# New call orders for the engines of a fused ConvMixer block: LayerNorm chain, convolution taps and output tiles reordered, eleven GpSimd additions turned into VectorE taps

## The chip, the cores and the metric

One core of a Trainium2 chip runs the whole kernel. The metric is the device time in microseconds (us) of one launch. TensorE is called PE in the views, VectorE is DVE, ScalarE is ACT, GpSimd is POOL and SyncE, which issues the transfers, is SP.

## The reference, cut to what matters

```
h = rmsnorm(x, norm_mix_g)                      # x: 1024 tokens x 1024 channels, float32
a_val, a_gate, b_in = split(h @ w_in)           # 512 | 512 | 512 channels
h = a_val * sigmoid(a_gate)
h = causal_dwconv(h, conv_a_w, conv_a_b)        # depthwise over tokens, 31 taps, 512 channels
ya = silu(layernorm(h, ln_a_g, ln_a_b))         # over the 512 channels of a token
yb = pool(b_in)                                 # 4 groups of 128 channels: trailing means over
                                                # 2, 4, 8, 16 tokens minus the token, then pool_w, scale
x = x + concat([ya, yb]) @ w_out
h = rmsnorm(x, norm_ffn_g)
gate, val = split(h @ w_up)                     # 2816 | 2816
x = x + (silu(causal_dwconv(gate, 3 taps)) * val) @ w_down
out = rmsnorm(x, norm_final_g)
```

## The kernel before

Every float32 matrix product is made of three passes over a high and a low part of each operand (ScalarE rounds to the high part, VectorE or GpSimd subtracts to get the low part). The 1024 tokens are held as 8 tiles of 128 (`m`); for the convolution and the pooling the layout is channels by tokens, 4 channel tiles `j` and two halves `h` of 512 tokens.

There is no scheduler. Each engine runs a list of calls written out by hand, and semaphores with counts hold the engines together. So whatever stands behind a waiting call on its engine waits too. The calls that matter here:

- **TensorE.** `in_part(n, h)` is one half of input-projection tile n. `ln_tokens(h, b)` transposes the convolved channels of a half to token rows (8 transposes), once all four `join(j, h)` are done. `in_head` and `in_tail` are the last piece of the input projection; their work covers the LayerNorm chain. `ln_back(h, b)` transposes back (its pieces go as ScalarE's `ln_z(h, i)` arrive). `pool_product(n)` is the linear map of a pool group and needs `diff_lo(n)`. `out(m, r)` multiplies token tile m with row pair r of w_out: r = 0 needs `ya_lo(h, 0)` and `ya_lo(h, 1)`, r = 1 needs `ya_lo(h, 2)` and `ya_lo(h, 3)`, r = 2 and 3 need `yb_lo`, and each needs its weight unit (6 + r) split by `unit_lo`. `t2(m)` transposes for the next layer.
- **VectorE.** A `tap(j, h)` multiplies a shifted half tile by a per-channel weight and adds it to a sum in PSUM slot3. `join(j, h)` adds GpSimd's sum to it; the sums of the four j share slot3, so the next tile's taps wait for the join. `make_u(j)` forms a_val times the sigmoid. `unit_lo(q, t)` is the low part of a weight half. `pool_difference(g)` turns a windowed sum into mean minus token (three instructions). `ln_stat`, `ln_aggr`, `ln_shift` are the LayerNorm statistics. `diff_lo`, `ya_lo`, `yb_lo` give the low parts that TensorE waits for, `x1(m)` adds the residual, `t2_lo` splits the transposed tile.
- **GpSimd.** `add(j, h, s)` adds the product of tap s (made by ScalarE's `product(j, h, s)` in a ring of 8 buffers) to its own sum. `window(g, b)` is a doubling step of the pooled sum of group g. `window(2, 1)` waits until `pool_difference(3)` is through, `window(1, 0)` until `pool_difference(2)` is, because they write into the same buffer.
- **ScalarE.** `half_hi(q, t)` is the high part of a weight half, `pool_tokens(g)` copies the pool channels out of PSUM, `diff_hi(n)` rounds a pool difference, `ln_std` is a square root, `ln_z` normalises, `ln_silu` applies SiLU and then rounds with a second instruction. Square root and SiLU use different function tables; a table load is an instruction of its own in the list (ACT_TABLE_LOAD). `sqrt_table()` runs a dummy square root so that the load happens there.

`LIGHT[j, h]` is the number of the first tap that VectorE takes: steps 1 to LIGHT - 1 are made by the product and add pair, the others up to 30 are VectorE's.

Of the kernel before, what the change touches and what calls it, by code (L numbers as in the profile page):

```python
# [2795 lines left out]
```

## Time and profile before

| | |
|---|---|
| median of 3 runs | 906.7 us (906.36 to 908.3) |
| profiled execution: its own time, its span | 907.15 us, 905.4 us |
| mean granted TensorE clock | 0.995 of full speed |
| TensorE busy | 887.9 us, 98% of the span |
| VectorE busy | 704.9 us, 78% |
| GpSimd busy | 674.9 us, 75% |
| ScalarE busy | 419.4 us, 46% |

The busy shares are means over a long, regular channel-pair loop (from about 280 us on) and the part in front of it. In a kernel whose TensorE is busy for 98% of the span, a change can win or lose time only where TensorE waits, or where its clock is not at full speed; so the waits of TensorE and the clock by stretch are read first, and then the engine that ends such a wait. A time in a timeline row is counted from the start of the span.

### The profile page before, as it was taken

How to read it: one execution, taken by the hardware profiler on the slowest of the kernel's cores; microseconds unless marked ns; L12 is line 12 of the kernel's file. 1: busy time of each engine (PE TensorE's matmuls, PEld its weight loads, DVE VectorE, ACT ScalarE, POOL GpSimd, SP SyncE). 2: the span in 40 equal slices, each digit the busy share in tenths (PEclk: the TensorE clock that was granted, in tenths of full speed). 3: DMA queues.
4: the chain of work that ended last, by engine and by line, in shares of the span. 5: the costliest groups of instructions: out<-in, count | busy, mean ns of one | idle time of the engine just before them, and what ended most of it. 6: DMA issues, size and time to landing. Idle time of an engine off the chain costs nothing.

```text
span 905.4 us, 11223 instructions
## 1 busy us (share of the span) xinstructions
PE 887.9 (98%) x4004; PEld 734.6 (81%) x4004; DVE 704.9 (78%) x760; ACT 419.4 (46%) x643; POOL 674.9 (75%) x506
## 2 busy tenths in 40 slices
PE   7999999999999999999999999999999999999997
PEld 6888887788888888888888888888888888888875
DVE  6799999997697895876858768587685876867668
ACT  8666656763564542433424434243342433424336
POOL 3679998682179896977959779597795977959822
PEclk9999999899999999999999999999999999999999
DMA  9221011151001112111121211212112021120114
GB/s 295 96 92 47 1 47 47 48 163 47 1 10 38 58 39 90 47 59 47 44 84 40 67 47 35 93 35 71 39 44 93 20 84 37 47 93 12 35 70 186
DMA packets 63285, 57.73 MB, mean 64 GB/s; under 512 B 2202, under 2 KB 56190, under 8 KB 63230
## 3 DMA queue, kind: packets, MB, share of 16 engines
q1 hardware_dynamic: 63230, 57.01, 19.8%
q8 instruction: 32, 0.52, 0.2%
q14 instruction: 23, 0.19, 0.1%
HBM read 52.81 MB, written 4.19 MB: 63 GB/s over the span
## 4 chain that ended last, share of the span: by engine, by line
PE 85%; DVE 9%; issue 2%; ACT 2%; DMA 1%; SPq 0%; POOL 0%; DVEq 0%; ACTq 0%; POOLq 0%
PE slot L2342 83%; DVE slot L1685 3%; DVE w_lo L1650 1%; PE slot L2374 1%; DMA x_sb<-in_x 1%; DVE act_lo L1779 1%; DVE tokens L1726 0%; ACT junk L984 0%; DVE act_lo L1785 0%; DVE slot L1980 0%; DVE bn L1737 0%; DVE act_lo L1760 0%; PE slot L2628 0%; ACT act_hi L993 0%; DVE conv L1696 0%
## 5 line engine op out<-in xcount | busy, mean ns | idle before, releaser
L771 POOL TENSOR_TENSOR ring<-raw,ring 128x512 fp32r<-128x512 f32 x200 | 275.4, 1397 | 106.0 <-ACT ring L1184 105.9
L1184 ACT ACTIVATE ring<-raw 128x512 fp32r<-128x512 f32 x204 | 121.0, 624 | 219.4 <-POOL raw L794 93.2
L2342 PE MATMUL slot<-act_hi,ring 128*128 128x512 f32 x680 | 219.8, 389 | 0.0
L1994 DVE TENSOR_TENSOR x_sb<-x_sb,slot 128x1024 f32<-128x1024 f32 x140 | 169.2, 1215 | 60.9 <-PE slot L2342 55.7
L2342 PE MATMUL slot<-sums,ring 128*128 128x512 f32 x780 | 186.9, 389 | 0.0
L2342 PEld LDWEIGHTS slot<-sums,ring 128*128 128x128 f32 x780 | 146.4, 188 | 30.4
L2342 PEld LDWEIGHTS slot<-act_hi,ring 128*128 128x128 f32 x680 | 127.6, 188 | 26.5
L733 POOL TENSOR_TENSOR conv<-conv,prod 128x512 f32<-128x512 f32 (+9 forms) x89 | 121.7, 1389 | 21.4 <-ACT prod L1099 14.6
L2342 PE MATMUL slot<-act_lo,ring 128*128 128x512 f32 x340 | 132.3, 389 | 0.0
L794 POOL TENSOR_TENSOR raw<-raw 128x512 f32<-128x512 f32 x88 | 121.6, 1382 | 13.1 <-POOL ring L771 3.4
L1685 DVE SCALAR_TENSOR_TENSOR slot<-x_sb,chan_head,slot 128x512 f32<-128x512 f32 (+16 forms) x143 | 102.0, 740 | 2.7
L2342 PE MATMUL slot<-ring,s_hi 128*128 128x512 f32 x320 | 98.7, 390 | 0.5 <-DVE x_sb L1994 0.5
L2342 PE MATMUL slot<-act_hi,w_hi 128*128 128x512 f32 x192 | 75.3, 392 | 0.0
L2342 PE MATMUL slot<-act_hi,w_lo 128*128 128x512 f32 x192 | 74.8, 390 | 0.0
L2342 PE MATMUL slot<-act_lo,w_hi 128*128 128x512 f32 x192 | 74.7, 389 | 0.0
L2342 PEld LDWEIGHTS slot<-act_lo,ring 128*128 128x128 f32 x340 | 63.8, 188 | 13.2
L2342 PEld LDWEIGHTS slot<-ring,s_hi 128*128 128x128 f32 x320 | 59.9, 188 | 13.5 <-POOL ring L771 0.9
L1099 ACT ACTIVATE prod<-x_sb,chan_head 128x512 f32<-128x512 f32 (+9 forms) x89 | 58.4, 712 | 25.8 <-POOL conv L733 24.3
L2342 PE MATMUL slot<-ring,s 128*128 128x512 f32 x160 | 62.3, 389 | 0.0
L2342 PE MATMUL slot<-ring,odd_hi 128*128 128x512 f32 x192 | 59.1, 389 | 0.0
L1882 DVE TENSOR_TENSOR slot<-u_sum,slot 128x512 f32<-128x512 f32 x21 | 14.6, 695 | 53.0 <-PE slot L2342 53.0
L2342 PE MATMUL slot<-w_hi,act_hi 128*128 128x512 f32 x128 | 52.0, 406 | 3.6 <-DVE act_lo L1760 3.3
(204 smaller groups left out, 1462.9 us busy)
## 6 DMA issues: line engine op xcount, KB each, us to landing
raw<-in_w_up SPq DMA_DIRECT2D x44, 256.0 KB, 2.9
raw<-in_w_up SPq DMA_DIRECT2D x22, 512.0 KB, 3.8
raw<-in_w_down SPq DMA_DIRECT2D x22, 512.0 KB, 3.2
x_sb<-in_x SPq DMA_DIRECT2D x12, 512.0 KB, 6.7
raw<-in_w_in SPq DMA_DIRECT2D x4, 1024.0 KB, 5.2
raw<-in_w_out SPq DMA_DIRECT2D x4, 1024.0 KB, 4.8
out<-raw SPq DMA_DIRECT2D x5, 512.0 KB, 2.6
raw<-in_w_in SPq DMA_DIRECT2D x4, 512.0 KB, 9.0
```

The costliest lines, as they stand in the source:

```text
L733: nc.gpsimd.tensor_tensor(dst, dst, prod[:, (n - 1) % RING, (s if h == 0 else 0):HALF], ALU.add).then_inc(light_step, 1)
L771: nc.gpsimd.tensor_tensor(block_at(n, 1), block_raw(n), block_at(n, 0).bitcast(F32), ALU.subtract).then_inc(block_lo, 1)
L794: nc.gpsimd.tensor_tensor(factor_raw(f, k), factor_raw(f, a), factor_raw(f, b), ALU.subtract).then_inc(factor_done, 1)
L1099: nc.scalar.activation(prod[:, (n - 1) % RING, a - h * HALF:HALF], u[:, j, a - s:(h + 1) * HALF - s], ACT.Copy, scale=chan_col(j, TAPS - 1 ...
L1184: nc.scalar.activation(block_at(n, 0), block_raw(n), ACT.Copy).then_inc(block_hi, 1)
L1650: nc.vector.tensor_tensor(half_of(w_lo[s][:, :], columns, t), half_of(raw[:, q % 2, :], columns, t), half_of(w_hi[s][:, :].bitcast(F32), c ...
L1685: op = nc.vector.scalar_tensor_tensor(dst, u[:, j, a - s:e - s], tap, dst, ALU.mult, ALU.add)
L1779: nc.vector.tensor_tensor(act_lo[:, CT + g, :], tokens[:, g, :], act_hi[:, CT + g, :].bitcast(F32), ALU.subtract).then_inc(act_lo_done, 1)
L1882: nc.vector.tensor_tensor(x7, u2_buf(f), x7, ALU.add).then_inc(sum_step, 1)
L1994: nc.vector.tensor_tensor(dst, dst, slot[part_slot(i, p)][:, :].rearrange("p (a n) -> p a n", a=2), ALU.add).then_inc(part_added, 1)
L2342: mm = nc.tensor.matmul(out_ap, st[s], mv[v], start=first and s == v == 0, stop=last and s == 1, skip_group_check=onto)
L2374: mm = nc.tensor.transpose(slot_of(n)[:, k * P:(k + 1) * P], tmp[:, m % 2, k * P:(k + 1) * P], ident[:, :])
```

## The change

The numbers of taps that GpSimd takes (`LIGHT`) go from 5, 20, 11, 12, 11, 14, 10, 14 to 5, 20, 8, 11, 9, 15, 7, 11 for tiles (0,0), (0,1), (1,0), (1,1), (2,0), (2,1), (3,0), (3,1). The call lists of all engines up to the channel-pair loop are set anew; the loop and what follows it stay. The numbers of the other calls stay the same. The core of the diff (the tables that repeat the lists, and most of the second half's order, are cut):

```diff
-        LIGHT = {(0, 0): 5, (0, 1): 20, (1, 0): 11, (2, 0): 11, (1, 1): 12, (3, 0): 10, (2, 1): 14, (3, 1): 14}
+        LIGHT = {(0, 0): 5, (0, 1): 20, (1, 0): 8, (1, 1): 11, (2, 0): 9, (2, 1): 15, (3, 0): 7, (3, 1): 11}
...
@@ GpSimd
+            add(1, 1, 6)
             window(3, 0)
-            add(3, 0, 4)
+            add(2, 1, 2)
             add(1, 1, 7)
+            window(3, 1)
+            adds(3, 0, 2, 5)
+            add(3, 1, 1)
+            add(1, 1, 8)
             add(3, 0, 5)
-            window(3, 1)
+            add(3, 1, 2)
+            window(3, 2)
+            add(1, 1, 9)
+            window(3, 3)
             add(3, 0, 6)
...
@@ ScalarE
-            half_hi(7, 1)
-            sqrt_table()
             diff_hi(0)
             ln_std(0, 0)
+            half_hi(7, 1)
+            ln_std(0, 1)
             ln_z(0, 0)
-            ln_std(0, 1)
             ln_z(0, 1)
             ln_z(0, 2)
+            half_hi(8, 0)
             ln_z(0, 3)
             pool_tokens(0)
+            diff_hi(1)
             ln_silu(0, 0)
             ln_silu(0, 1)
-            diff_hi(1)
             pool_output(0)
...
@@ VectorE
+            join(3, 0)
             unit_lo(6, 1)
-            tap(1, 1)
             pool_difference(3)
-            taps((3, 0, 3))
-            join(3, 0)
-            taps((3, 1, 2))
-            unit_lo(7, 0)
             ln_stat(0, 0)
             ln_stat(0, 1)
+            ln_stat(0, 2)
             ln_aggr(0, 0)
-            ln_stat(0, 2)
+            ln_stat(0, 3)
+            tap(1, 1)
+            ln_aggr(0, 1)
             ln_shift(0, 0)
-            ln_stat(0, 3)
-            ln_aggr(0, 1)
             tap(3, 1)
             ln_shift(0, 1)
+            unit_lo(7, 0)
+            unit_lo(7, 1)
+            pool_difference(2)
             diff_lo(0)
-            unit_lo(7, 1)
             tap(1, 1)
-            pool_difference(2)
+            taps((3, 1, 2))
+            diff_lo(1)
             ya_lo(0, 0)
             ya_lo(0, 1)
...
@@ TensorE
+            in_part(10, 0)
             in_part(9, 0)
-            in_part(10, 0)
...
             ln_back(0, 0)
+            pool_product(0)
             ln_back(0, 1)
-            pool_product(0)
             out(0, 0)
```

VectorE, before, around the last join of the first half: from `pool_difference(3)` to the first `ln_aggr`. The conv row is `join(3, 0)`, w_lo is `unit_lo`, the edge row and the two tokens rows are `pool_difference`, bn is `ln_stat`, and slot3 rows are taps.

```order
L1724 TENSOR_TENSOR edge<-tmp,inv_count 128x15
L1726 SCALAR_TENSOR_TENSOR tokens<-tmp,tokens 128x1009
L1730 TENSOR_TENSOR tokens<-edge,tokens 128x15
L1685 SCALAR_TENSOR_TENSOR slot3<-x_sb,chan_head,slot3 128x484
L1685 SCALAR_TENSOR_TENSOR slot3<-x_sb,chan_head,slot3 128x483
L1685 SCALAR_TENSOR_TENSOR slot3<-x_sb,chan_head,slot3 128x482
L1696 TENSOR_TENSOR conv<-slot3,conv 128x502
L1682 TENSOR_SCALAR slot3<-x_sb,chan_head 128x512
L1685 SCALAR_TENSOR_TENSOR slot3<-x_sb,chan_head,slot3 128x512
L1650 TENSOR_TENSOR w_lo1<-raw,w_hi1 128x1024
L1737 BN_STATS bn<-slot1 128x6 x2
L1745 BN_AGGR mean_var<-bn 128x2 x2
```

The same place of VectorE's list in the change:

```order
L1670 SCALAR_TENSOR_TENSOR slot3<-x_sb,chan_head,slot3 128x483
L1670 SCALAR_TENSOR_TENSOR slot3<-x_sb,chan_head,slot3 128x482
L1681 TENSOR_TENSOR conv<-slot3,conv 128x505
L1635 TENSOR_TENSOR w_lo0<-raw,w_hi0 128x1024
L1709 TENSOR_TENSOR edge<-tmp,inv_count 128x15
L1711 SCALAR_TENSOR_TENSOR tokens<-tmp,tokens 128x1009
L1715 TENSOR_TENSOR tokens<-edge,tokens 128x15
L1722 BN_STATS bn<-slot1 128x6 x2
L1722 BN_STATS bn<-slot2 128x6
L1730 BN_AGGR mean_var<-bn 128x2 x2
```

`pool_difference(3)` and a weight half have moved from in front of the join to between the join and the statistics; two taps and the weight half w_lo1 that stood there have gone behind the statistics.

ScalarE, before, over the LayerNorm of the first half. tokens is `pool_tokens`, act_hi<-tokens is `diff_hi`, std is `ln_std`, conv is `ln_z`, w_hi is `half_hi`, and the slot and act_hi<-slot pair is `ln_silu`.

```order
L1010 ACTIVATE w_hi1<-raw 128x1024
L1108 ACT_TABLE_LOAD
L1108 ACTIVATE warm_ln<-eps 128x1
L1145 ACTIVATE act_hi<-tokens 128x1024
L1114 ACTIVATE std<-mean_var,eps 128x2
L1122 ACTIVATE conv<-slot1,shift,rstd 128x512
L1114 ACTIVATE std<-mean_var,eps 128x2
L1122 ACTIVATE conv<-slot1,shift,rstd 128x512
L1122 ACTIVATE conv<-slot2,shift,rstd 128x512 x2
L1059 ACTIVATE tokens<-slot0 128x1024
L1131 ACT_TABLE_LOAD
L1131 ACTIVATE slot1<-slot1,chan_rest 128x512
```

And in the change:

```order
L1133 ACTIVATE act_hi<-tokens 128x1024
L1102 ACT_TABLE_LOAD
L1102 ACTIVATE std<-mean_var,eps 128x2
L998 ACTIVATE w_hi1<-raw 128x1024
L1102 ACTIVATE std<-mean_var,eps 128x2
L1110 ACTIVATE conv<-slot1,shift,rstd 128x512 x2
L1110 ACTIVATE conv<-slot2,shift,rstd 128x512
L998 ACTIVATE w_hi2<-raw 128x1024
L1110 ACTIVATE conv<-slot2,shift,rstd 128x512
L1047 ACTIVATE tokens<-slot0 128x1024
L1133 ACTIVATE act_hi<-tokens 128x1024
L1119 ACT_TABLE_LOAD
```

The table load has moved from in front of `diff_hi(0)` to behind it, and two weight halves and `diff_hi(1)` now stand between the first square root and the first SiLU.

## Rows read from the trace of the kernel before

**Rows 1.** Waits of PE (us in total, times, longest).

```profile
PE slot L2342 <- DVE act_lo L1760: 3.3, 1, 3.3
...
PE slot L2342 <- DVE act_lo L1785: 0.3, 1, 0.3
```

**Rows 2.** Stretches: PE, PEld, DVE, ACT, POOL busy; granted clock, DMA share, GB/s.

```profile
153.80:160.60 6.80, 3.53 (x23) 2.67 (x21) 6.80 (x9) 6.71 (x10) 3.65 (x3) 0.91 0.27 81
160.60:166.40 5.80, 5.74 (x14) 4.34 (x15) 5.80 (x7) 3.92 (x6) 5.72 (x6) 0.51 0.23 91
...
184.00:213.60 29.60, 29.29 (x138) 24.38 (x139) 28.93 (x40) 14.19 (x22) 24.67 (x19) 1.00 0.42 119
```

**Rows 3.** Timeline of PE: start us, us, engine, instruction [idle before, releaser].

```profile
146.60 1.91 PE L2450 MATMUL slot<-ident,conv 128*128 128x128 f32 x16
...
153.81 2.16 PE L2462 MATMUL slot<-ident,conv 128*128 128x128 f32 x16
...
160.66 0.76 PE L2342 MATMUL slot<-w_hi,act_hi 128*128 128x512 f32 x1 [3.30 <-DVE act_lo L1760]
```

**Rows 4.** Two pieces of the chain that ended last: start, us, what.

```profile
32.47 76.22 PE slot L2342 x336
...
213.62 0.87 PE slot L2450 x8
```

**Rows 5.** Timeline of DVE, 88 to 146 us, same columns.

```profile
88.01 1.23 DVE L1712 TENSOR_TENSOR x_sb<-slot,tmp 128x1024 f32<-128x1024 f32 x1 [0.90 <-ACT tmp L1053]
...
109.77 1.22 DVE L1712 TENSOR_TENSOR x_sb<-slot,tmp 128x1024 f32<-128x1024 f32 x1 [0.93 <-ACT tmp L1053]
...
133.80 1.22 DVE L1650 TENSOR_TENSOR w_lo<-raw,w_hi 128x1024 fp32r<-128x1024 f32 x1
...
140.18 0.74 DVE L1724 TENSOR_TENSOR edge<-tmp,inv_count 128x15 f32<-128x15 f32 x1
...
143.15 2.23 DVE L1685 SCALAR_TENSOR_TENSOR slot<-x_sb,chan_head,slot 128x484 f32<-128x484 f32 x3
145.41 0.68 DVE L1696 TENSOR_TENSOR conv<-slot,conv 128x502 f32<-128x502 f32 x1
```

**Rows 6.** Timeline of POOL: twenty additions, then the first window step.

```profile
93.03 26.60 POOL L733 TENSOR_TENSOR conv<-conv,prod 128x511 f32<-128x511 f32 x20 [0.25 <-ACT conv L1079]
120.70 1.89 POOL L719 TENSOR_TENSOR tmp<-tokens 128x1023 f32<-128x1023 f32 x1 [1.07 <-ACT tokens L1059]
```

**Rows 7.** Timeline of DVE, 148 to 161 us.

```profile
148.82 1.29 DVE L1737 BATCH_NORM_STATS2 bn<-slot 128x6 f32<-128x512 f32 x2
...
155.13 2.30 DVE L1650 TENSOR_TENSOR w_lo<-raw,w_hi 128x1024 fp32r<-128x1024 f32 x1
...
158.01 0.15 DVE L1724 TENSOR_TENSOR edge<-tmp,inv_count 128x7 f32<-128x7 f32 x1
...
159.29 1.27 DVE L1760 TENSOR_TENSOR act_lo<-slot,act_hi 128x512 fp32r<-128x512 f32 x2
```

**Rows 8.** Timeline of ACT, 144 to 160 us.

```profile
144.33 1.05 ACT L1010 ACTIVATE w_hi<-raw 128x1024 fp32r<-128x1024 f32 x1
145.40 1.28 ACT L1108 ACT_TABLE_LOAD   x1
...
149.24 1.06 ACT L1145 ACTIVATE act_hi<-tokens 128x1024 fp32r<-128x1024 f32 x1 [2.34 <-PE slot L2342]
...
152.40 2.20 ACT L1122 ACTIVATE conv<-slot,shift,rstd 128x512 f32<-128x512 f32 x3
...
155.55 1.28 ACT L1131 ACT_TABLE_LOAD   x1
...
158.90 0.60 ACT L1134 ACTIVATE act_hi<-slot 128x512 fp32r<-128x512 f32 x1
```

**Rows 9.** Timeline of DVE: twelve taps, then the last two joins.

```profile
202.26 8.52 DVE L1685 SCALAR_TENSOR_TENSOR slot<-x_sb,chan_head,slot 128x512 f32<-128x512 f32 x12
210.82 1.29 DVE L1696 TENSOR_TENSOR conv<-slot,conv 128x512 f32<-128x512 f32 x2
```

More of the change, by code:

```diff
@@ L1355, in _ @@
             product(0, 1, 17)
+            first_tap(1, 1)
+            half_hi(4, 1)
             product(1, 0, 3)
-            half_hi(4, 1)
-            product(1, 0, 4)
-            product(1, 0, 7)
-            products(1, 0, 5, 7)
-            products(0, 1, 18, 20)
-            first_tap(1, 1)
-            product(1, 0, 8)
-            gate_sigmoid(2)
-            product(1, 0, 9)
-            product(1, 1, 2)
+            product(0, 1, 18)
+            half_hi(5, 0)
+            product(0, 1, 19)
@@ L1374, in _ @@
-            product(2, 0, 2)
-            product(1, 1, 3)
-            product(2, 0, 5)
+            product(2, 0, 6)
+            product(1, 1, 4)
+            product(1, 1, 3)
+            product(2, 0, 3)
+            product(2, 0, 5)
+            product(2, 0, 4)
+            product(1, 1, 6)
+            gate_sigmoid(3)
+            half_hi(5, 1)
             product(2, 0, 7)
-            product(2, 1, 1)
-            first_tap(2, 1)
+            half_hi(6, 0)
+            product(2, 1, 2)
@@ L1380, in _ @@
+            product(1, 1, 5)
             product(2, 0, 8)
-            product(2, 0, 6)
-            products(1, 1, 5, 7)
-            product(2, 0, 10)
-            product(1, 1, 4)
-            gate_sigmoid(3)
-            product(2, 0, 9)
-            product(3, 0, 2)
-            product(3, 0, 1)
             first_tap(3, 0)
             product(3, 0, 3)
-            half_hi(5, 1)
+            half_hi(6, 1)
+            product(3, 0, 1)
+            product(1, 1, 7)
+            pool_tokens(3)
@@ L1392, in _ @@
+            product(3, 0, 5)
+            pool_tokens_half()
+            product(1, 1, 9)
+            product(3, 0, 2)
             product(3, 0, 4)
-            half_hi(6, 0)
-            pool_tokens(3)
             first_tap(3, 1)
-            product(1, 1, 7)
+            product(3, 1, 2)
+            product(1, 1, 8)
             product(3, 1, 1)
-            product(3, 0, 7)
-            product(3, 0, 5)
-            products(1, 1, 8, 10)
             product(3, 0, 6)
             product(3, 1, 3)
-            pool_tokens_half()
@@ L1476, in _ @@
             s3_high(4)
+            high(0, B11)
             s1_high(4)
-            high(0, B11)
-            s4_high(4)
             t2_std(5)
@@ L1484, in _ @@
             high(0, T1)
-            s2_high(4)
+            s4_high(4)
             a22_high(5)
@@ L1490, in _ @@
             t2_std(6)
-            high(0, T3)
+            s2_high(4)
             a22_high(6)
@@ L1494, in _ @@
             s1_high(6)
+            high(0, T3)
+            sqrt_table()
+            s3_high(6)
             s2_high(5)
-            s3_high(6)
             p1_copy(0)
@@ L2031, in _ @@
             unit_lo(3, 1)
-            taps((0, 0, 2))
+            taps((0, 0, 7))
             taps((0, 1, 2))
-            taps((0, 0, 5))
-            tap(0, 1)
             tap(0, 0)
-            taps((0, 1, 2))
+            taps((0, 1, 3))
             tap(0, 0)
@@ L2041, in _ @@
             taps((0, 1, 2))
-            taps((1, 0, 6))
+            taps((1, 0, 5))
             unit_lo(4, 0)
-            tap(1, 0)
             tap(0, 1)
             unit_lo(4, 1)
-            taps((1, 0, 9))
+            taps((1, 0, 13))
             make_u(2)
+            taps((1, 0, 2))
+            join(0, 1)
             tap(1, 0)
-            join(0, 1)
-            tap(1, 1)
-            tap(1, 0)
-            taps((1, 1, 2))
-            tap(1, 0)
-            taps((1, 1, 2))
-            tap(1, 0)
+            taps((1, 1, 3))
+            taps((1, 0, 2), (1, 1, 2))
             join(1, 0)
@@ L2059, in _ @@
             unit_lo(5, 0)
-            taps((2, 0, 5))
+            taps((2, 0, 3))
             tap(1, 1)
@@ L2063, in _ @@
             taps((1, 1, 2))
+            taps((2, 0, 2))
+            tap(1, 1)
+            taps((2, 0, 3))
+            make_u(3)
             tap(2, 0)
@@ L2066, in _ @@
             tap(2, 0)
-            make_u(3)
-            taps((2, 0, 7))
+            unit_lo(5, 1)
+            taps((2, 0, 3))
             tap(1, 1)
-            taps((2, 0, 2))
+            taps((2, 0, 5))
+            join(2, 0)
+            taps((1, 1, 2), (3, 0, 2))
+            taps((3, 0, 3))
             tap(1, 1)
-            join(2, 0)
-            taps((3, 0, 3))
-            unit_lo(5, 1)
+            taps((3, 0, 4))
+            tap(1, 1)
+            tap(3, 0)
+            unit_lo(6, 0)
             tap(3, 0)
@@ L2114, in _ @@
             yb_lo(1)
+            tap(3, 1)
             diff_lo(2)
@@ L2119, in _ @@
             diff_lo(3)
-            tap(3, 1)
             yb_lo(2)
+            join(1, 1)
+            tap(2, 1)
             unit_lo(9, 0)
-            join(1, 1)
+            taps((3, 1, 2))
+            tap(2, 1)
+            yb_lo(3)
             tap(3, 1)
             unit_lo(9, 1)
-            yb_lo(3)
-            tap(2, 1)
-            taps((3, 1, 2))
-            tap(2, 1)
-            taps((3, 1, 2))
+            taps((2, 1, 2), (3, 1, 2))
+            tap(3, 1)
             taps((2, 1, 2))
             x1(0)
-            taps((2, 1, 2))
-            x1(1)
             tap(2, 1)
             tap(3, 1)
+            taps((2, 1, 2))
+            tap(3, 1)
+            x1(1)
             norm_apply(FFN, 0)
+            tap(3, 1)
+            norm_apply(FFN, 1)
+            taps((3, 1, 2), (2, 1, 2))
+            t2_lo(0)
+            taps((3, 1, 2), (2, 1, 2))
             tap(2, 1)
-            norm_apply(FFN, 1)
-            taps((2, 1, 3))
-            t2_lo(0)
+            x1(2)
+            taps((3, 1, 2), (2, 1, 2))
             tap(3, 1)
-            taps((2, 1, 2))
-            taps((3, 1, 2))
-            taps((2, 1, 2))
-            taps((3, 1, 2))
-            tap(2, 1)
-            tap(3, 1)
-            tap(2, 1)
             join(2, 1)
@@ L2677, in _ @@
             out(1, 0)
+            out(0, 1)
+            pool_product(2)
             out(1, 1)
-            pool_product(2)
-            out(0, 1)
             out(1, 2)
@@ L2706, in _ @@
             out(4, 1)
+            out(5, 1)
+            t2(3)
             out(5, 0)
-            t2(3)
-            out(5, 1)
             t2(4)
```

179 lines of the change are left out of this document (75 added, 104 removed), and 45 rows, old and new, of tables (ADDS, HI_PIECES, LO_PIECES, PE_ORDER).

## The prediction

> **What bounds the kernel now.** The profile has TensorE busy for 98% of the span, so I read its waits first. In front of the channel-pair loop, behind the opening 30 us, which the change leaves alone, there is one large wait: 3.3 us for the low part of ya, and 0.3 us for that of yb [rows 1]. The timeline places the large one: the transposes back (`ln_back`) start at 153.81, and `out(0, 0)` starts at 160.66 after 3.30 us of idling [rows 3]. Then the clock by stretch: from 160.6 to 166.4 it is granted at 0.51, the lower level of 1.2 GHz, after TensorE had been idle for half of the stretch before [rows 2]. Fourteen matmuls take 5.74 us there, 0.41 us each, against 76.22 / 336 = 0.227 us at 2.4 GHz [rows 2, 4]; those at half rate, 0.427 us apart, cost some 13 x 0.20 = 2.7 us. So this place costs 3.3 + 2.7 = 6.0 us, and with the 0.3 us it is all that an order of this part can win. Elsewhere TensorE goes without a gap, and whatever makes its next input late by more than its slack is paid in full.
>
> What ends the 3.3 us wait is one chain: `join(3, 0)` on VectorE at 145.41 [rows 5], `ln_tokens` on TensorE from 146.60 [rows 3], the statistics from 148.82 [rows 7], square roots and `ln_z` on ScalarE, table load at 155.55, two SiLU pairs to 159.5 [rows 8], and `ya_lo` from 159.29 to 160.56 [rows 7]. VectorE and ScalarE are both full over it (6.80 and 6.71 of 6.80 us from 153.8 to 160.6 [rows 2]), so what is put into the chain on either one lengthens it.
>
> **The taps.** Eleven additions leave GpSimd (26.60 / 20 = 1.33 us each [rows 6], 14.6 us) and eleven taps come to VectorE (8.52 / 12 = 0.71 us each [rows 9], 7.8 us); ScalarE loses eleven products. GpSimd's relief buys nothing by itself: its first window step waits for ScalarE's copy of pool tokens, at 120.70 [rows 6], which comes out of TensorE's order. It gets there after 46 additions in place of 53, waits there, and then has four more additions than before between that step and `window(3, 3)`, 5.3 us: its last addition for tile (3,0) ends at about 143 to 146.
>
> Eight of the eleven taps are in the first half. Counted through the list, `make_u(2)` stands two taps later than before, 1.4 us, of which 0.90 us of idling covers part [rows 5]: +0.5. `make_u(3)` stands two more taps later, +1.4, less its 0.93 us of idling [rows 5]: 110.8 in place of 109.77, +1.0. From there to `join(3, 0)` there are 42 taps in place of 37 (+3.6), two weight halves in place of three (-1.2 [rows 5]), and `pool_difference(3)` has gone (143.15 - 140.18 = 3.0 [rows 5]): -0.6. The join starts at 145.41 + 0.4 = about 145.9, ends at 146.5, and TensorE's `ln_tokens` keeps its start near 146.6. This part costs 0 to 1 us; I take none.
>
> **The LayerNorm chain.** Between the join and the first `ln_stat` stand a weight half (1.2 us clean [rows 5], 2.3 at most [rows 7]) and `pool_difference(3)` (159.29 - 158.01 = 1.3 clean [rows 7], 3.0 at most). GpSimd is held at `window(2, 1)` meanwhile, so I stay near the clean ends: 146.5 + 1.5 + 1.5 = 149.6, bounds 149.0 and 151.8.
>
> From 149.6 on ScalarE's list, which is serial: `diff_hi(0)` needs that pool difference, 1.0; table load 1.3, now behind it; first root 0.3; `half_hi(7, 1)` 1.0; second root 0.3; three `ln_z` at 0.7, 2.1; `half_hi(8, 0)` 1.0; the fourth `ln_z` 0.7; `pool_tokens(0)` 1.0 [rows 8]. Sum 8.7: 158.3. `diff_hi(1)` now stands in front of the SiLUs and needs `pool_difference(2)`, which VectorE reaches behind four statistics, the aggregates, two taps and the shifts (5.0 us), two weight halves (2.4 to 3.5) and its own 1.3: 149.6 + 9.2 = 158.8. Then 1.0 for it, 1.3 for the table load, 2.6 for two SiLU pairs (156.85 is where the load of 155.55 ends, 159.5 where the second pair does [rows 8]), 0.7 for `ya_lo`: 164.4. On VectorE itself `diff_lo(0)`, three taps, `diff_lo(1)` and the two `ya_lo` behind 158.8 give 1.2 + 2.1 + 1.2 to 2.0 + 1.2 = 164.5 to 165.3. I take 165.0 for the start of `out(0, 0)`: **+4.3 us**, with bounds 163.4 (join early enough, no wait for a port) and 168.
>
> TensorE has little to fill that with. `in_tail` ends at 153.8 as before; `ln_back(0, 0)` ends with the fourth `ln_z` at about 157.3, `pool_product(0)` waits for `diff_lo(0)` near 160. They lie in the idle time. They may also leave TensorE at 2.4 GHz when `out(0, 0)` starts: 0 to 2.7 us back.
>
> The Trainium skill ("ScalarE: Activation LUTs", "What ACT_TABLE_LOAD costs") puts a switch at 2.66 us, a load of 1283 ns and a drain of 1380 ns. The trace agrees on the load and not on the drain: 1.28 us at 155.55, in the slot straight behind the copy before it. By that section's figure the sum would be 1.4 us larger.
>
> **Up to the second join.** Before, VectorE needs 212.1 - 160.5 = 51.6 us from `ya_lo(0, 1)` to the end of `join(3, 1)` [rows 7, 9], and TensorE starts `ln_tokens(1, 0)` at 213.62 [rows 4], 1.5 us later. After, between the same two calls: one tap more (+0.7), `diff_lo(1)` moved ahead (-1.4), `x1(2)` moved in (+1.2): +0.5. Its `yb_lo(1)` waits for `pool_product(1)`, behind the late `out(0, 0)`: 0 to 1.5. So the join ends at 164.9 + 52.1 = 217.0 to 218.5. TensorE does the same calls: 165.0 + 52.96 - 0.3 = 217.7, less what the clock gives back. Both say about 218.0: **+4.4 us** in all. The clock's gift is worth little, since VectorE is just as late. ScalarE and GpSimd have eleven pairs less to do by then and their last addition fits, about 214.
>
> **The rest.** The second LayerNorm has three `out` calls between its transposes, as much as before, and one call of slack; the moved `sqrt_table()` finds its table loaded; `s4_high(4)` behind `high(0, T1)` waits for the same release as its neighbours, 0.3 us that 1.5 us of slack cover. I cost them at nothing, 0.5 us if not covered. From the loop on nothing changes.
>
> Sum: 907.15 own time + 4.4 = 911.6; the median of before is 0.45 below its profiled run, so **911.1 us**. Its own range is 909.0 to 913.0.
>
> **Rivals.**
> - *VectorE falls further behind in the second part* (0.13). For it: it is 28.93 us busy of 29.60 from 184 to 213.6 [rows 2]; `unit_lo(9, 1)` is now just ahead of `out(0, 3)`, and port waits of the 155.13 kind (1.1 us over the clean one [rows 5, 7]) may fall on four or five of its operations. Against: GpSimd has less to do. Join at 221, +7.5: 914.2.
> - *Not slower: the clock stays up and the ports are free* (0.13). `pool_product(0)` and `ln_back` keep TensorE at 2.4 GHz (-2.7), and GpSimd, lighter and often held, makes VectorE wait less: some 2.5 us of waits lie in 163 to 213. Then `out(0, 0)` starts at 163.4 (+2.7), VectorE's join is at 163.3 + 52.1 - 2.6 = 212.8, and the net is 2.7 - 0.3 - 2.7 = -0.3: 906.4. It decides for this case if TensorE's clock is at 1.00 when `out(0, 0)` starts, and that is by 163.4. The Trainium skill ("GPSIMD Engine Reference", "8. Key points") has GpSimd share its SBUF interfaces with VectorE instructions with two SBUF inputs; the weight halves of 1.22 and 2.30 us agree, and by that rule the taps, with one input in PSUM, would not wait.
> - *The stall goes* (0.07). If the inputs of `out(0, 0)` came by 157.3, stall and slow clock go: -6.0, 900.7. Against it stands ScalarE's serial sum above, which has no slack of 7 us; it would need rows half as long.
> - The forecast has the rest (0.67).
>
> **Numbers.** Within 0.2% (904.9 to 908.5) is about what a measurement of this kernel can't tell from no change. Faster: the last rival and a little, 0.08. Same: the second one and the low tail of the forecast, 0.14. Slower: 0.78. For eight in ten the range reaches down to the second rival and up to the first: 906.4 to 914.2.
>
> **What would show it.** `join(3, 0)` near 146; the first statistics at 149 to 151; a table load on ScalarE behind `diff_hi(0)` at 150 to 152; idle time of TensorE between 153.8 and 165 of 7 us in place of 3.3; the start of `out(0, 0)` at 164 to 166; `ln_tokens(1, 0)` at 217 to 219. I am wrong if the join comes before 143 or a weight half and a table load cost nothing in the chain.

## The result, and the profile after

The changed kernel takes 909.2 us against 906.7 us (medians of 7 runs each): ratio 1.0024, 95% interval 1.0014 to 1.0034, so it is slower, by 1.3 to 3.1 us (2.2 us by the ratio, 2.5 by the two medians). The direction was forecast and the place was right; the forecast of +4.4 us was about twice too much. The profiled execution took 909.44 us with a span of 907.6 us, 2.3 us more than before.

The waits of TensorE after (us in total, times, longest) show that the one wait of 3.3 us [rows 1] has become a row of smaller ones:

```profile
PE slot L2440 <- ACT conv L1110: 1.6, 2, 1.2
PE slot L2320 <- DVE act_lo L1764: 1.5, 1, 1.5
PE slot L2320 <- DVE act_lo L1745: 1.5, 1, 1.5
...
PE slot L2320 <- DVE act_lo L1770: 0.9, 1, 0.9
```

L2440 is `ln_back`, L1764 `diff_lo`, L1745 `ya_lo`, L1770 `yb_lo`: 5.5 us in place of 3.6 us. The stretches of after, in the columns of [rows 2]:

```profile
153.80:160.60 6.80, 3.92 (x14) 2.76 (x15) 6.76 (x10) 6.74 (x9) 4.21 (x4) 0.75 0.42 155
160.60:166.40 5.80, 4.32 (x15) 3.38 (x14) 5.80 (x6) 4.90 (x8) 5.66 (x5) 0.50 0.00 0
166.40:184.00 17.60, 17.60 (x76) 14.47 (x76) 14.65 (x19) 8.81 (x11) 6.34 (x6) 0.97 0.00 1
184.00:213.60 29.60, 28.73 (x134) 23.58 (x133) 29.25 (x40) 16.60 (x26) 19.97 (x15) 1.00 0.42 125
```

VectorE, third, is full up to 166.4 and then no longer: 14.65 of 17.60 us. The timeline of TensorE:

```profile
146.15 1.91 PE L2428 MATMUL slot<-ident,conv 128*128 128x128 f32 x16
...
156.26 0.44 PE L2440 MATMUL slot<-ident,conv 128*128 128x128 f32 x2 [1.17 <-ACT conv L1110]
158.21 0.77 PE L2320 MATMUL slot<-act_hi,pw_hi 128*128 128x512 f32 x1 [1.51 <-DVE act_lo L1764]
160.91 1.91 PE L2440 MATMUL slot<-ident,conv 128*128 128x128 f32 x8
164.30 0.77 PE L2320 MATMUL slot<-w_hi,act_hi 128*128 128x512 f32 x1 [1.48 <-DVE act_lo L1745]
...
216.48 1.91 PE L2428 MATMUL slot<-ident,conv 128*128 128x128 f32 x16
```

`out(0, 0)` starts at 164.30 in place of 160.66 [rows 3], `ln_tokens(1, 0)` at 216.48. Between the end of `in_tail` and `out(0, 0)` TensorE idles for 4.6 us in place of 3.3; the rest of the delay is work at the lower clock, the six matmuls from 158.21 (0.43 us each) and the eight transposes from 160.91.

Three marks cut the execution of every kernel here in the same way: T0, where `ln_tokens(0, 1)` starts; O, where `out(0, 0)` starts; T1, where `ln_tokens(1, 0)` starts (in the timeline of before this is 213.46).

| kernel | T0 | T0 to O | O to T1 | T1 to the end of the span | ratio to before (95%) |
|---|---|---|---|---|---|
| before | 146.60 | 14.06 | 52.80 | 691.94 | |
| after | 146.15 | 18.15 | 52.18 | 691.12 | 1.0024 (1.0014 to 1.0034) |
| e1_scalar | 146.16 | 18.13 | 52.31 | 691.10 | 1.0026 (1.0017 to 1.0035) |
| e2_vector | 146.34 | 16.71 | 50.95 | 691.20 | 0.9998 (0.9989 to 1.0007) |
| e3_both | 146.45 | 15.37 | 51.26 | 691.12 | 0.9988 (0.9980 to 0.9997) |
| e4_fill_after | 146.75 | 18.15 | 50.73 | 691.17 | 1.0009 (1.0000 to 1.0018) |
| e5_fill_before | 146.65 | 14.07 | 53.70 | 691.98 | 1.0012 (1.0003 to 1.0021) |
| e6_chain | 145.72 | 18.64 | 51.23 | 692.01 | 1.0036 (1.0022 to 1.0049) |
| e7_late | 145.68 | 14.05 | 52.83 | 691.34 | 0.9993 (0.9984 to 1.0002) |
| e8_both_fill | 146.53 | 15.30 | 51.23 | 691.24 | 0.9984 (0.9975 to 0.9993) |
| e9_yb_back | 146.56 | 15.30 | 54.48 | 693.26 | 1.0031 (1.0022 to 1.0040) |
| e10_yb | 145.72 | 15.32 | 52.47 | 691.19 | 0.9997 (0.9988 to 1.0006) |
| e11_chain_late | 146.43 | 18.65 | 51.27 | 691.35 | 1.0031 (1.0020 to 1.0043) |
| e12_no_late | 146.40 | 18.16 | 52.31 | 692.33 | 1.0046 (1.0033 to 1.0059) |

The marks come from one profiled execution of each kernel, the ratios from its timed runs. So the changed kernel loses 4.09 us up to O, and gets 0.62 us back up to T1 and 0.82 us behind it: +2.65 us. T0 itself lies 0.45 us earlier, but that is no effect of the change: it lies between 145.68 and 146.75 in the fourteen profiles, and the difference is there at the start already: the same eight transposes of the opening start at 31.44 in before, 31.00 in after, and between 30.55 and 31.60 over all fourteen.

### The profile page after: what moved, and what is told of

Same layout as the page of the kernel before. It is cut to its first block, busy times and chain, and to the rows that moved or that the text cites. A ratio compares the mean times of both kernels' runs of the same rounds, so it can differ in the third digit from the quotient of the medians.

```text
span 907.6 us, 11201 instructions
## 1 busy us (share of the span) xinstructions
PE 889.6 (98%) x4004; PEld 736.5 (81%) x4004; DVE 705.1 (78%) x771; ACT 411.8 (45%) x632; POOL 658.0 (72%) x495
## 4 chain that ended last, share of the span: by engine, by line
PE 85%; DVE 11%; issue 2%; ACT 2%; DMA 1%; SPq 0%; DVEq 0%; ACTq 0%
PE slot L2320 83%; DVE slot L1670 5%; DVE w_lo L1635 1%; PE slot L2352 1%; DMA x_sb<-in_x 1%; DVE act_lo L1764 1%; ACT junk L972 0%; DVE slot L1965 0%; DVE act_lo L1770 0%; DVE slot L1667 0%; DVE tokens L1711 0%; DVE conv L1681 0%; DVE bn L1722 0%; DVE x_sb L1697 0%; PE slot L2606 0%
## 5 line engine op out<-in xcount | busy, mean ns | idle before, releaser
L733 POOL TENSOR_TENSOR conv<-conv,prod 128x512 f32<-128x512 f32 (+7 forms) x78 | 105.4, 1365 | 42.5 <-ACT prod L1087 35.9
L1670 DVE SCALAR_TENSOR_TENSOR slot<-x_sb,chan_head,slot 128x512 f32<-128x512 f32 (+17 forms) x154 | 109.6, 741 | 2.8
L1087 ACT ACTIVATE prod<-x_sb,chan_head 128x512 f32<-128x512 f32 (+6 forms) x78 | 51.7, 713 | 29.7 <-POOL conv L733 27.6
```

The source lines that it names most:

```text
L733: nc.gpsimd.tensor_tensor(dst, dst, prod[:, (n - 1) % RING, (s if h == 0 else 0):HALF], ALU.add).then_inc(light_step, 1)
L1087: nc.scalar.activation(prod[:, (n - 1) % RING, a - h * HALF:HALF], u[:, j, a - s:(h + 1) * HALF - s], ACT.Copy, scale=chan_col(j, TAPS - 1 ...
L1670: op = nc.vector.scalar_tensor_tensor(dst, u[:, j, a - s:e - s], tap, dst, ALU.mult, ALU.add)
```

## The experiments

All are timed in 5 rounds against the kernel before; each row above is one of them.

**Which engine sets `out(0, 0)`.** e1_scalar puts ScalarE's part of the chain back:

```diff
+half_hi(7, 1)
+sqrt_table()
 diff_hi(0)
 ln_std(0, 0)
-half_hi(7, 1)
 ln_std(0, 1)
...
-half_hi(8, 0)
 ln_z(0, 3)
 pool_tokens(0)
-diff_hi(1)
 ln_silu(0, 0)
 ln_silu(0, 1)
+diff_hi(1)
...
+half_hi(8, 0)
 pool_output(1)
```

> The changed kernel with ScalarE's part of the LayerNorm chain as it was before: a weight half and the table load ahead of diff_hi(0), the other weight half and diff_hi(1) behind the SiLUs. Taps, VectorE's and TensorE's orders stay changed. The theory that the chain is bound by both engines: ScalarE's second SiLU copy ends near 160 in place of 161.95, but VectorE's diff_lo(1), still ahead of ya_lo, now waits for diff_hi(1) behind the SiLUs, to about 161 to 162.5, so out(0,0) starts at 163.5 to 165.5: nothing gained, 908.5 to 910, ratio 1.002 to 1.003. The rival that ScalarE alone sets it: out(0,0) at 160.7 to 161.5, ratio 1.0000 to 1.0005. The rival that the taps on VectorE cost it: ratio stays 1.0024, with ya_lo late although both its inputs are there.

e2_vector moves one call of VectorE:

```diff
-diff_lo(1)
 ya_lo(0, 0)
 ya_lo(0, 1)
+diff_lo(1)
 yb_lo(0)
```

> The changed kernel with one call of VectorE moved: diff_lo(1) behind ya_lo(0,0) and ya_lo(0,1) in place of ahead of them. Theory of the chain: the two ya_lo then wait for ScalarE's SiLU copies, whose second ends at 161.95, so out(0,0) starts at about 162.7 in place of 164.3, 1.6 us earlier, of which the end keeps 0.8 to 1.6 (ratio 1.0007 to 1.0016). Rival of the taps: VectorE does the same work up to the second join, which stays its bound, so the end is the same, ratio 1.0024. The rival that the wait for GpSimd's port only moves on to ya_lo: out(0,0) at 164 as before the move.

e3_both has both edits.

> The changed kernel with both edits: ScalarE's LayerNorm part as it was before, and diff_lo(1) behind the two ya_lo. The eleven taps on VectorE, GpSimd's list, the join order and TensorE's order stay changed. Theory of the chain: ya_lo waits for the SiLU copies that end near 160 to 160.5, out(0,0) starts at 160.7 to 161.5, and the time is that of the kernel before within 0.5 us, ratio 0.9995 to 1.0008. Rival that the taps cost it: VectorE is late at the second join all the same, ln_tokens(1,0) at 215.5 or later, ratio 1.0015 or more.

VectorE's timeline of after:

```profile
145.11 0.68 DVE L1681 TENSOR_TENSOR conv<-slot,conv 128x505 f32<-128x505 f32 x1
...
148.17 1.88 DVE L1722 BATCH_NORM_STATS2 bn<-slot 128x6 f32<-128x512 f32 x3
...
157.99 2.20 DVE L1670 SCALAR_TENSOR_TENSOR slot<-x_sb,chan_head,slot 128x512 f32<-128x512 f32 x3
160.09 2.91 DVE L1764 TENSOR_TENSOR act_lo<-tokens,act_hi 128x1024 fp32r<-128x1024 f32 x1
162.92 1.28 DVE L1745 TENSOR_TENSOR act_lo<-slot,act_hi 128x512 fp32r<-128x512 f32 x2
...
171.33 1.28 DVE L1770 SCALAR_TENSOR_TENSOR act_lo<-slot,chan_rest,act_hi 128x1024 fp32r<-128x1024 f32 x1 [2.81 <-ACT act_hi L1138]
```

and the same place in e2_vector:

```profile
160.99 0.69 DVE L1745 TENSOR_TENSOR act_lo<-slot,act_hi 128x512 fp32r<-128x512 f32 x1 [0.63 <-ACT act_hi L1122]
162.26 0.69 DVE L1745 TENSOR_TENSOR act_lo<-slot,act_hi 128x512 fp32r<-128x512 f32 x1 [0.58 <-ACT act_hi L1122]
162.87 2.47 DVE L1764 TENSOR_TENSOR act_lo<-tokens,act_hi 128x1024 fp32r<-128x1024 f32 x1
```

In after VectorE has no gap from 145.11 to 164.2 and `ya_lo` waits for nothing but its turn behind `diff_lo(1)`: VectorE sets O. So ScalarE's order alone gives back nothing (e1: 18.13 against 18.15 us); `diff_lo(1)` even waits 0.37 us there for `diff_hi(1)`, which e1 puts behind the SiLUs, but then takes 2.44 us in place of 2.91 and ends at the same 163.0. With `diff_lo(1)` out of the way ScalarE sets it, 0.6 us of waiting at each `ya_lo`, and only then ScalarE's order counts as well (16.71, then 15.37 us). That one call moved gives back the whole 0.24% was more than I expected (0.08 to 0.17%; O itself, at 163.05, is 0.35 us behind my 162.7): beside 1.44 us up to O, another 1.23 us came back behind it, as VectorE's idling at 171.33 went and TensorE's clock was up again at 163.2 and not at 167.4. e3, which keeps all eleven taps on VectorE, is faster than the kernel before by 0.12% (interval 0.03 to 0.20%), which was better than my range. It has the change's late part too, which alone gives 0.9993 (e7, below), so what is left for the taps, their orders and the rest of the chain is a gain of 0.05%, which these intervals don't tell from nothing.

**The chain without the taps.** e6_chain is the kernel before with the change's order of the LayerNorm chain alone, on ScalarE (what e1 undoes) and on VectorE:

```diff
-unit_lo(6, 1)
 tap(1, 1)
-pool_difference(3)
 taps((3, 0, 3))
 join(3, 0)
-taps((3, 1, 2))
-unit_lo(7, 0)
+unit_lo(6, 1)
+pool_difference(3)
 ln_stat(0, 0)
...
+unit_lo(7, 0)
+unit_lo(7, 1)
+pool_difference(2)
 diff_lo(0)
-unit_lo(7, 1)
 tap(1, 1)
-pool_difference(2)
+taps((3, 1, 2))
+diff_lo(1)
 ya_lo(0, 0)
 ya_lo(0, 1)
...
```

> The kernel before with the change's order of the LayerNorm chain alone, on ScalarE and VectorE: the weight half and pool_difference(3) behind join(3,0), the table load behind diff_hi(0), weight halves between the roots and between the ln_z, pool_difference(2), three taps and diff_lo(1) ahead of ya_lo. No tap leaves GpSimd, TensorE's order stays. Theory of the chain: join(3,0) comes 4 us earlier, which buys nothing since TensorE reaches ln_tokens no earlier than 146; out(0,0) starts at 163.5 to 165, and the time is 2 to 3.5 us above before, ratio 1.0022 to 1.0038. Rival that the taps cost the 2.2 us and the chain only moves work from one side of the join to the other: ratio 1.0000 to 1.0008.

Its timeline of VectorE:

```profile
147.67 1.90 DVE L1736 BATCH_NORM_STATS2 bn<-slot 128x6 f32<-128x512 f32 x3 [0.89 <-PE slot L2449]
...
160.15 2.90 DVE L1778 TENSOR_TENSOR act_lo<-tokens,act_hi 128x1024 fp32r<-128x1024 f32 x1
162.98 1.28 DVE L1759 TENSOR_TENSOR act_lo<-slot,act_hi 128x512 fp32r<-128x512 f32 x2
```

The join came early and bought nothing: the statistics waited 0.89 us for TensorE's `ln_tokens`. They start 0.5 us before those of after, and the two weight halves behind them take 3.06 us in place of 2.57; from `pool_difference(2)` (155.63, 155.57 in after) to `ya_lo` it is the schedule of after to 0.1 us on the clock of the span, without a tap taken from GpSimd. So the chain's order makes the 4.1 to 4.6 us up to O (18.64 us in e6, 18.15 in after, 14.06 in before), and e6, at 1.0036, is in the range that I gave the chain. Which of its moved calls costs how much was tried for two of its parts only, in e1 and e2.

**What the clock is worth.** e4_fill_after and e5_fill_before let TensorE do transposes that nobody reads while it would idle:

```diff
 for i in range(HT):
+    if (h, b, i) == (0, 0, HT - 1):
+        fill_turns(SLOT[n], HT - 1, 9)
     pe.wait_ge(z_done, HT * h + i + 1)
...
 slot_read(J_POOL[n])
+if n == 0:
+    fill_turns(SLOT[J_POOL[0]], 0, 13)
...
 pool_product(0)
+fill_turns(SLOT[J_BACK[0][1]], 0, 29, J_BACK[0][1])
 ln_back(0, 1)
 out(0, 0)
```

(`fill_turns(s, k, n, job)` does n transposes of `ident` into column block k of slot s. e5 has 27 of them, ahead of `pool_product(0)` alone.)

> The changed kernel, in which TensorE does transposes of the identity that nobody reads in the idle time of the LayerNorm chain: 9 ahead of the last pair of ln_back(0,0), 13 ahead of pool_product(0), 29 ahead of ln_back(0,1). Nothing else differs. out(0,0) still starts at about 164.3, since VectorE sets it, but the granted clock stays at 1.00 there, in place of half until 167.45. The theory that the clock's loss is paid in full, since VectorE itself waits 2.81 us for pool_product(1) behind out(0,0): 1.0 to 1.6 us faster than the changed kernel, ratio 1.0006 to 1.0013. The rival, as in the prediction, that VectorE is just as late and the clock is worth little: ratio 1.0020 to 1.0024. If the clock falls all the same, nothing is told.

> The kernel before, with 27 transposes of the identity ahead of pool_product(0) in its 3.3 us of idle time, read by nobody. If the clock stays at 1.00, out(0,0) starts at 160.7 as before and its matmuls and those behind save up to 2.7 us. VectorE never idles between 160 and 212 in the kernel before, and its second join ends 1.3 us ahead of ln_tokens(1,0): so 1.3 us are to be had by this theory, ratio 0.9983 to 0.9988. Rival that TensorE alone sets the end: 2.7 us, ratio 0.9970. Rival that the clock was no cost: ratio 1.0000.

Stretches of TensorE (us busy, granted clock) in e4_fill_after:

```profile
160.60:166.40 5.80, 5.74 (x45) 1.00 0.02 8
166.40:169.20 2.80, 2.80 (x14) 1.00 0.00 0
```

in e5_fill_before, and under them the row of its timeline with the wait that came of it:

```profile
160.60:163.60 3.00, 2.88 (x12) 1.00 0.38 154
163.60:165.90 2.30, 0.12 (x2) 1.00 0.00 0
165.90:169.20 3.30, 3.30 (x8) 0.50 0.01 2
```

```profile
165.88 0.78 PE L2342 MATMUL slot<-act_hi,pw_hi 128*128 128x512 f32 x1 [2.18 <-DVE act_lo L1785]
```

and in the kernel before, over the same stretches:

```profile
160.60:163.60 3.00, 2.94 (x7) 0.50 0.43 173
163.60:165.90 2.30, 2.30 (x6) 0.50 0.01 4
165.90:169.20 3.30, 3.30 (x15) 0.95 0.00 0
```

In after the clock was worth what it cost: from O to T1 50.73 in place of 52.18 us, timed 1.0009 in place of 1.0024 (these intervals overlap a little; it is the 1.45 us between the marks that shows it). In before the filled stall gained nothing and cost 0.12% (interval 0.03 to 0.21%), against what I expected and said: `out(0, 0)` at 2.4 GHz ends 2.3 us earlier, and then TensorE waits 2.18 us for VectorE's `diff_lo(1)` (162.52) and `yb_lo(0)` (164.55 to 165.82), which stand behind three taps. They come when they came in before, to 0.06 us, so the filling has not delayed them. TensorE's clock is at 0.50 from 165.9, right behind that wait, so 3.3 us at the lower level follow and O to T1 is 0.9 us longer. Filling that second wait as well was not tried.

**The orders behind the second join.** In all profiles with the change's late part (that of e9_yb_back excepted, where tiles behind T1 came late too) T1 lies 0.6 to 0.8 us nearer to the end than in before. e7_late has that part alone; on VectorE:

```diff
 ln_stat(1, 1)
-ln_stat(1, 2)
 ln_aggr(1, 0)
-ln_shift(1, 0)
+ln_stat(1, 2)
 ln_stat(1, 3)
+ln_shift(1, 0)
 ln_aggr(1, 1)
 ln_shift(1, 1)
+norm_apply(FFN, 2)
 ya_lo(1, 0)
 ya_lo(1, 1)
-norm_apply(FFN, 2)
+norm_apply(FFN, 3)
...
 s2_make(4)
+x1(5)
 s3_low(4)
...
```

with `ln_tokens(1, 1)` straight behind `ln_tokens(1, 0)` and `t2(3)` ahead of `out(5, 0)` on TensorE, and `t2_std(3)` ahead of the roots on ScalarE, whose rounding calls behind them are reordered too (and one dummy root of 0.18 us comes in, without a table load).

> The kernel before with the part of the change that lies behind the second join alone: TensorE's order of the tiles and transposes from ln_tokens(1,0) on, ScalarE's and VectorE's orders of the second LayerNorm and of the tiles behind it. Taps, LayerNorm chain and everything up to join(3,1) stay as before. From the start of ln_tokens(1,0) to the end all four kernels with this part took 0.74 to 0.88 us less than the kernel before. Theory that this part gives it: ratio 0.9991 to 0.9994, with no wait for sums at 277. Rival, as in the prediction, that this part is worth nothing and the difference came from what reached it: ratio 0.9998 to 1.0003.

e12_no_late is the counterpart: the changed kernel with that part as before. e11_chain_late is the kernel before with the chain of e6 and the late part of e7, that is the change without its taps and its order up to the second join.

> The changed kernel with the orders behind the second join as before: TensorE from ln_tokens(1,0) on, ScalarE's and VectorE's second LayerNorm and what follows it. The theory that this part gives 0.6 us: ratio 1.0024 plus 0.0006, 1.0027 to 1.0034, with a wait for sums near 280. Rival that this part is worth nothing, as the prediction had it: ratio 1.0022 to 1.0026.

> The kernel before with two parts of the change: its order of the LayerNorm chain, and its order behind the second join (the two edits of the earlier runs together). What is left of the change is not in it: the eleven taps stay on GpSimd, with the orders of taps, joins and products that go with them, and TensorE's order up to the second join. The theory that the chain and the late part make the whole difference and the taps are free: 1.0036 less 0.0007, ratio 1.0024 to 1.0032, as the changed kernel within 0.1%. Rival that the taps cost VectorE time after all and the rest hides it: ratio below 1.0018. Rival that the move of the taps gained: ratio over 1.0036.

From T1 to the end: 691.34 and 691.35 us with the late part, 691.94 to 692.33 us without. e7 has 0.9993, which doesn't exclude 1 (interval to 1.0002). e12 has 1.0046, above my range and above the 1.0024 of after, with intervals that just touch; its profile has 1.2 us more behind T1, so by the profiles the late part is worth 0.6 us in the kernel before (0.66 from e6 to e11) and 1.2 us in the changed one, by the timed ratios 0.6 and 2.0. Which of its calls gives it was not tried. The wait in e12 (row of the waits of TensorE in e12_no_late) is that of the kernel before as well, 0.2 us for VectorE's sums ahead of `product(0, T2)`, and neither after nor e7 has it:

```profile
PE slot L2319 <- DVE sums L1824: 0.2, 1, 0.2
```

The row understates it. The start times of TensorE's matmuls in before, around that wait:

```profile
276.99 0.39 PE L2342 MATMUL slot<-act_hi,ring 128*128 128x512 f32 x1
277.60 2.97 PE L2342 MATMUL slot<-sums,even 128*128 128x512 f32 x12 [0.22 <-DVE sums L1840]
```

The two starts are 0.61 us apart where 0.227 is usual, so the place costs 0.38 us; a second gap, ahead of the transposes at 252.71, costs 0.17 us and is listed as no wait. e7 has neither, and the two make 0.55 of its 0.6 us. e12 has both as well (0.61 and 0.40 us between starts); the other half of its 1.2 us stays open. e11, at 1.0031, is not to be told from after (their intervals overlap): the eleven taps, with the orders that go with them, cost or give less than some 0.2%.

**Trying to go further.** e8_both_fill is e3 with filling transposes (1, 26 and 4 at the three places).

> The changed kernel with ScalarE's LayerNorm part and the place of diff_lo(1) as before (which was faster than before by 0.12%), and with transposes of the identity in TensorE's idle time: 1 ahead of the last pair of ln_back(0,0), 26 ahead of pool_product(0), 4 ahead of ln_back(0,1). There VectorE's second join ended 0.3 us ahead of ln_tokens(1,0) and VectorE did not idle from 160 to 212. Theory that VectorE bounds this stretch: out(0,0) at full clock gives at most 0.3 to 0.5 us, ratio 0.9983 to 0.9988. Rival that TensorE bounds it: 1.5 us, ratio 0.9972.

It has the lowest ratio, 0.16% below the kernel before (interval 0.07 to 0.25%) and in my range for a stretch bound by VectorE, but it is not to be told from e3, and from O to T1 it is no shorter (51.23 and 51.26 us): at full clock TensorE waits for VectorE, 0.19 us at `out(1, 0)` and 0.82 us for `yb_lo(3)`. e10_yb ("the last run" in its text is e8) moves `yb_lo(3)`, and e9_yb_back gives two taps back to GpSimd as well:

```diff
 unit_lo(9, 0)
+yb_lo(3)
 taps((3, 1, 2))
 tap(2, 1)
-yb_lo(3)
 tap(3, 1)
 unit_lo(9, 1)
```

```diff
 product(2, 1, 14)
-t2_hi(0)
 product(2, 1, 11)
 product(2, 1, 13)
+products(3, 1, 11, 13)
+t2_hi(0)
 t2_std(2)
...
-taps((3, 1, 2), (2, 1, 2))
-tap(3, 1)
+taps((3, 1, 1), (2, 1, 2))
 join(2, 1)
```

> The kernel of the last run (the changed kernel with ScalarE's LayerNorm part and the place of diff_lo(1) as before, and the filling transposes), with yb_lo(3) on VectorE ahead of the three taps in front of it. TensorE waited 0.82 us for it at 183.9. The theory that VectorE bounds this stretch through the low parts, not through its join: the wait goes, since ScalarE has its high part ready at 181.5, and ln_tokens(1,0), where VectorE's join ends 0.3 us earlier, keeps 0.3 to 0.8 us of it: ratio 0.9975 to 0.9981. The rival that the join is VectorE's real bound: the wait moves there, ratio 0.9982 to 0.9986.

> As the run with yb_lo(3) moved, and two of the eleven taps, taps 11 and 12 of tile (3,1), back on GpSimd, with their products ahead of t2_hi(0) on ScalarE. VectorE's second join comes 1.4 us earlier and GpSimd's last addition ends near 210. The theory that the taps cost nothing where the join has slack: at most 0.3 to 0.5 us better than without the two (what the join held back), ratio 0.9972 to 0.9978. Rival that the taps on VectorE cost their 0.71 us each: 1.4 us better, ratio 0.996 to 0.9968. Rival that GpSimd's additions come late at the join: no better or up to 1 us worse.

Both missed; e9 with a loss of 0.34% to e10, above even the rival with late additions. The wait of TensorE in e10_yb, and the row of VectorE's timeline that shows why:

```profile
PE slot L2321 <- DVE w_lo L1636: 1.7, 1, 1.7
```

```profile
180.75 1.28 DVE L1771 SCALAR_TENSOR_TENSOR act_lo<-slot,chan_rest,act_hi 128x1024 fp32r<-128x1024 f32 x1 [0.98 <-ACT act_hi L1138]
```

The moved call waits 0.98 us for ScalarE, `unit_lo(9, 1)` behind it takes 1.92 us in place of 1.22 and so ends 1.7 us late, and its consumer `out(0, 3)` waits 1.7 us where `yb_lo(3)` had cost 0.8 us. In e9_yb_back, the wait of TensorE and then the rows of VectorE's and ScalarE's timelines:

```profile
PE slot L2430 <- DVE conv L1684: 2.2, 1, 2.2
```

```profile
207.07 1.23 DVE L1630 TENSOR_TENSOR act_lo<-slot,act_hi 128x1024 fp32r<-128x1024 f32 x1 [2.96 <-ACT act_hi L982]
205.40 0.73 ACT L1088 ACTIVATE prod<-x_sb,chan_head 128x512 f32<-128x512 f32 x1 [2.17 <-POOL conv L734]
```

`t2_hi(0)` now stands on ScalarE behind products, and VectorE's `t2_lo(0)` waits 2.96 us for it; VectorE has two taps less (1.4 us) to do, and still TensorE waits 2.2 us for the join. ScalarE's products reuse a ring that GpSimd's additions free, and the last of them, at 205.40, waited 2.17 us for such an addition, right ahead of `t2_hi(0)` at 206.03. What a tap at this place is worth stays open: the edit moved more than the taps.

## Why the prediction was right or wrong

**The taps: right.** I had `join(3, 0)` at 145.9 and TensorE unmoved. It came at 145.11, 0.3 us early once the 0.45 us of the opening are allowed for, and TensorE did not wait for it. e3, which is no slower than before or e7 with all eleven taps on VectorE, and e11, which is as slow as after without them, show that the time hangs on something else.

**The LayerNorm chain: right in place and in size, the size in part by luck.** I forecast +4.3 us for the start of `out(0, 0)` and it was +3.64 on the clock of the span, +4.09 from T0. The parts differ and cancel. The statistics came at 148.17, 1.4 us ahead of my 149.6. The table load took its 1.28 us, as counted:

```profile
148.79 1.06 ACT L1133 ACTIVATE act_hi<-tokens 128x1024 fp32r<-128x1024 f32 x1 [4.19 <-PE slot L2320]
149.88 1.28 ACT L1102 ACT_TABLE_LOAD   x1
151.17 0.29 ACT L1102 ACTIVATE std<-mean_var,eps 128x2 f32<-128x2 f32 x1
...
161.45 0.60 ACT L1122 ACTIVATE act_hi<-slot 128x512 fp32r<-128x512 f32 x1
```

In this timeline of ScalarE in after the load follows the copy 0.03 us after its end and the root follows the load at once: the drain of 1380 ns of the Trainium skill ("ScalarE: Activation LUTs", "What ACT_TABLE_LOAD costs") doesn't show here either. ScalarE's last copy for `ya_lo(0, 1)` ended at 162.05 where my ladder said 163.7; VectorE's `diff_lo(1)` took 2.91 us where I had 1.2 to 2.0. So VectorE decided, as my second count had it ("164.5 to 165.3"), and not ScalarE. That count began with `pool_difference(2)` done at 158.8; it was done at 156.9, and from there to O it took 7.4 us in place of my 5.7 to 6.5. Two of the signs failed here: I had 7 us of idle time of TensorE where it was 4.6, and I had called myself wrong if a weight half and a table load cost nothing in the chain. Those on ScalarE did cost nothing while `diff_lo(1)` stood ahead of `ya_lo` (e1), and 1.3 us once it did not (16.71 to 15.37 us, e2 to e3).

**Up to the second join: here the forecast failed.** The step is "the clock's gift is worth little, since VectorE is just as late". Two things in it were wrong.

VectorE was not late by itself. My 52.1 us from `ya_lo(0, 1)` to the end of `join(3, 1)` were met on paper (164.20 to 216.18, 0.30 us ahead of `ln_tokens(1, 0)`), but 2.81 us of them are idling at `yb_lo(1)`, behind `pool_product(1)`, behind `out(0, 0)`: I had written 0 to 1.5 us for that wait and added it to the work. The join comes late because TensorE does: in e4, where `out(0, 0)` runs at full clock, it ends at 215.32, again 0.31 us ahead of `ln_tokens(1, 0)`. VectorE's work itself shrank. The groups of VectorE from `ya_lo` to the join (xcount, busy us, mean ns, idle us before) in before:

```profile
L1779 DVE TENSOR_TENSOR act_lo<-tokens,act_hi 128x1024 fp32r<-128x1024 f32 x3 | 5.7, 1899 | 0.0
...
L1724 DVE TENSOR_TENSOR edge<-tmp,inv_count 128x3 f32<-128x3 f32 (+1 forms) x2 | 1.0, 489 | 0.0
```

and in after:

```profile
L1764 DVE TENSOR_TENSOR act_lo<-tokens,act_hi 128x1024 fp32r<-128x1024 f32 x2 | 2.5, 1228 | 0.0
...
L1709 DVE TENSOR_TENSOR edge<-tmp,inv_count 128x3 f32<-128x3 f32 (+1 forms) x2 | 0.3, 148 | 0.0
```

One `diff_lo`, 2.11 us long, has left the stretch. The other two took 5.7 - 2.1 = 3.6 us and take 2.5, the edge products 1.0 and 0.3: 1.8 us of waiting inside these instructions went, while the four weight halves took 5.8 us in place of 5.3. So an engine that was full, and seemed to bound the stretch, had a surplus of some 1.3 us, and idled for TensorE.

TensorE therefore kept what the clock gave. The clock was at its lower level until 167.4, 3.1 us beyond the start of `out(0, 0)`, against 5.6 us before; by the matmuls at 0.427 in place of 0.227 us that is 1.2 us less, of which 0.54 us went into a longer stall at `yb_lo(3)` (0.87 against 0.33 us). 0.62 us were left. e4 shows that the rest of the slow stretch is paid in full as well, 1.45 us. My opening sentence, that the clock costs the kernel before 2.7 us which an order could win, does not hold for a filled stall, by e5: `diff_lo(1)` stood behind it with the same lateness. The change had moved `diff_lo(1)` ahead of `ya_lo` and so taken that second bound away; what made the chain longer made the stretch behind it shorter.

**The rest: a term put at nothing.** "I cost them at nothing": the late part gave 0.82 us by the profile (0.6 by e7, 1.2 by e12). "Elsewhere TensorE goes without a gap" was wrong with it: the kernel before has two small gaps behind T1, 0.38 and 0.17 us, that e7 has not.

The sum as measured is 4.09 - 0.62 - 0.82 = 2.65 us; less the opening's 0.45 it is the 2.2 us between the two spans. The timed runs, whose openings differ from run to run, give 1.3 to 3.1 us, which holds both. Of my +4.4 us, 4.3 stood on the chain and 0.1 on all the rest; the chain holds, and the rest should have been -1.4. Among the rivals the second one ("the clock stays up and the ports are free") was right in part: VectorE's waits inside instructions fell by some 1.3 us where it counted on 2.6, but not ahead of O, where `diff_lo(1)` took 2.91 us. The clock did not stay up, and its own condition, 163.4 for the start of `out(0, 0)`, was not met. VectorE did not fall behind, and the stall did not go.

## What to carry to other kernels

When a stall is lengthened, filled or run at another clock, look for the next input that is late behind it: here `diff_lo(1)` stood either in front of `out(0, 0)` or right behind it, and its place decided both what the chain cost and whether a higher clock was worth anything. An engine that is 98% busy in a stretch need not bound it: part of that time can be waits inside its instructions, which change when the neighbour's work moves. And before a rewritten order is given up, its calls are worth moving back one at a time: here one of them held the whole loss, as timed.
